# A mixture-of-experts stage: the weights become the moving operand, in float32r high and low parts

## The chip, the cores and the metric

The kernel runs on one core of one Trainium2 chip. The metric is the device time of one execution in microseconds; the time shown is the median of three runs. A core has TensorE (PE: matmul instructions, and PEld: the loads of its stationary operand), VectorE (DVE), ScalarE (ACT), GpSimd (POOL) and SyncE (SP), which here only issues transfers. Each engine takes its own instructions in order, and they wait for one another by semaphores. Transfers are issued from the queues of SP, ACT and POOL and run on 16 DMA engines.

## The reference

One layer of a hybrid streaming encoder for 1024 prompt frames and 64 sample frames, width 1024. Only its last part is touched by the change: each of 1088 tokens picks 2 of 32 experts, and each expert is a gated pair of matmuls and a third one.

```python
def _hier_moe(h, ...):
    ...
    gate = jax.nn.softmax(top_v, axis=-1) * g_w
    eid = grp[:, None] * EXPERTS_PER_GROUP + top_i
    return _grouped_experts(xf, eid, gate, w_gate_e, w_up_e, w_down_e).reshape(B, T, D)

def expert_block(args):
    xblk, e = args
    hdn = jax.nn.silu(xblk @ w_gate_e[e]) * (xblk @ w_up_e[e])
    return hdn @ w_down_e[e]
```

`w_gate_e` and `w_up_e` are 1024 x 512 for each expert, `w_down_e` is 512 x 1024, all float32: 2 MB each.

## The kernel before, in words

The layer runs as a sequence of blocks of code, with all engines meeting between them: `normalize`, `forget_gates`, `attend`, `project`, `recurrent`, `project`, and then `back`: `merge` (output product, second norm, routing logits), `route` (which expert each token takes, and its slot), `experts`, and `combine` (each token gathers its two results). Routing puts the tokens into blocks of up to `CAP` = 96 slots, each block of one expert; with this input there are 32 blocks, and the number of loop passes `n` is read at run time (`passes`), as is each block's expert (`expert_of`).

`experts` works on one block at a time. SP loads the block's 96 rows of x (`load_x`), PE transposes them (`turn_x`, 8 transposes into `e_xT_ps`), DVE copies them to `e_xT`. PE computes gate and up with the weights as the stationary operand (128 x 128) and the 96 tokens as the moving one, 32 matmuls each, so that the result lies with hidden units on partitions. ACT applies silu, DVE multiplies by up and so writes `e_hT`, which is already the stationary operand of the down product; there the weights move, 512 columns at a time. ACT copies `e_y_ps` out and stores y. All this is float32: the trace shows each such matmul as two matmul instructions. There are two buffers of x, gate, up, down and y; `u` is the buffer's number. The expert's gate and up are loaded when the block two earlier has ended its up product (`up_ready`), its down when that block's down product has ended (`y_ready`). The first expert's weights are loaded during `merge`, the second's during `route` (`w.second`).

The other stages (`project`, `attend`, `recurrent`) already use the helper `product`: both operands are split into a float32r high part (a cast on ACT) and a low part (a subtraction on DVE), and three matmuls, high by high, high by low and low by high, take the place of one. `alone` increments a semaphore that nobody waits for; it only stands between two waits.

Of the kernel before, what the change touches and what calls it, by code (L numbers as in the profile page):

```python
# [19 lines left out]
F32 = mybir.dt.float32  # L20
# [108 lines left out]
def normalize(nc, g):  # L129

    with ExitStack() as ctx:
# [11 lines left out]
        sem = g.sem  # L143
# [118 lines left out]
def forget_gates(nc, g):  # L262


    with ExitStack() as ctx:
# [12 lines left out]
        sem = g.sem  # L278
# [478 lines left out]
def attend(nc, g):  # L757
# [45 lines left out]
    with ExitStack() as ctx:  # L803
# [43 lines left out]
        with nc.Block() as block:  # L847
            @block.sync
            def _(sp):
# [24 lines left out]
                load_past_k(0)  # L874
                store_kv(0)
# [444 lines left out]
def merge(nc, g, w, x1, xn2, logits):  # L1320

    R = GROUPS + EXPERTS
    with ExitStack() as ctx:
# [17 lines left out]
        with nc.Block() as block:  # L1341
            @block.sync
            def _(sp):
# [8 lines left out]
                w.load_in(sp, g, 0, 0)  # L1352
                w.load_down(sp, g, 0, 0)
# [84 lines left out]
def route(nc, g, w, xn2, logits, gates, slots, passes, expert_of):  # L1438
# [4 lines left out]
    with ExitStack() as ctx:  # L1443
# [167 lines left out]

class ExpertWeights:

    def __init__(self, nc, g, ctx):
        sb = lambda name, shape: ctx.enter_context(nc.sbuf_tensor("e_" + name, shape, F32))
        self.gate = [sb("gate0", [P, KT, F_EXP])]
        self.up = [sb("up0", [P, KT, F_EXP])]
        self.down = [sb("down0", [P, FT, D])]  # L1620
        self.gate_loaded, self.up_loaded, self.down_loaded = ([g.sem(f"e_{n}_loaded{u}") for u in range(2)]
                                                              for n in ("gate", "up", "down"))

    def second(self, nc, ctx):
        sb = lambda name, shape: ctx.enter_context(nc.sbuf_tensor("e_" + name, shape, F32, side="right"))
        self.gate.append(sb("gate1", [P, KT, F_EXP]))
        self.up.append(sb("up1", [P, KT, F_EXP]))
        self.down.append(sb("down1", [P, FT, D]))

    def load_in(self, sp, g, u, e):  # L1630
        into = lambda w: w[0, bass.ds(e, 1)].rearrange("o (k p) n -> p (o k) n", p=P)
        sp.dma_start(self.gate[u][:, :, :], into(g.w_gate_e)).then_inc(self.gate_loaded[u], 16)
        sp.dma_start(self.up[u][:, :, :], into(g.w_up_e)).then_inc(self.up_loaded[u], 16)

    def load_down(self, sp, g, u, e):
        sp.dma_start(self.down[u][:, :, :], g.w_down_e[0, bass.ds(e, 1)].rearrange("o (k p) n -> p (o k) n", p=P))\
            .then_inc(self.down_loaded[u], 16)


def experts(nc, g, w, passes, expert_of):  # L1640


    with ExitStack() as ctx:
        sb = lambda name, shape, dt=F32: ctx.enter_context(nc.sbuf_tensor("e_" + name, shape, dt))
        xb = [sb(f"x{u}", [CAP, D]) for u in range(2)]
        xT = sb("xT", [P, KT, CAP])
        act_sb = sb("act", [P, FT * CAP])
        hT = sb("hT", [P, FT * CAP])
        y_sb = [sb(f"y{u}", [CAP, D]) for u in range(2)]

        xT_ps = ctx.enter_context(nc.psum_tensor("e_xT_ps", [P, 2, BANK], F32))
        gate_ps = ctx.enter_context(nc.psum_tensor("e_gate_ps", [P, BANK], F32))
        up_ps = ctx.enter_context(nc.psum_tensor("e_up_ps", [P, BANK], F32))
        y_ps = ctx.enter_context(nc.psum_tensor("e_y_ps", [CAP, D], F32))
        sem = lambda name: g.sem("e_" + name)
        x_loaded = [sem(f"x_loaded{u}") for u in range(2)]
        x_turned, xT_ready, gate_ready, up_ready, act_ready, h_ready, y_ready, y_kept = (
            sem("x_turned"), sem("xT_ready"), sem("gate_ready"), sem("up_ready"), sem("act_ready"), sem("h_ready"),
            sem("y_ready"), sem("y_kept"))
        y_stored = [sem(f"y_stored{u}") for u in range(2)]  # L1660
        limits = dict(min_val=EXPERTS // 2, max_val=BLOCKS_MAX // 2)

        with nc.Block() as block:
            @block.sync
            def _(sp):
                n = sp.value_load(passes[0:1, 0:1], **limits)

                def load_x(b, u):
                    sp.dma_start(xb[u][:, :], g.slot_x[bass.ds(b * CAP, CAP), :]).then_inc(x_loaded[u], 16)

                load_x(0, 0)
                load_x(1, 1)
                with sp.Fori(0, n - 1) as i:
                    for u in range(2):
                        b = i * 2 + u
                        e = sp.value_load(expert_of[0:1, bass.ds(b + 2, 1)], min_val=0, max_val=EXPERTS - 1)
# [8 lines left out]
                load_x(n * 2, 0)  # L1685

            @block.tensor
            def _(pe):
                te = nc.tensor

                def turn_x(u):
                    for k in range(KT):
                        last = te.transpose(xT_ps[:, k // 4, (k % 4) * CAP:(k % 4 + 1) * CAP], xb[u][:, k * P:(k + 1) * P],
                                            g.ident[0:CAP, 0:CAP])
                    last.then_inc(x_turned, 1)

                n = pe.value_load(passes[0:1, 0:1], **limits)
                pe.sem_inc(y_kept, 1)
                pe.sem_inc(x_turned, 1)
# [202 lines left out]
```

## Time and profile before

| what | value |
|---|---|
| median of 3 runs (lowest to highest) | 2829.99 us (2828.66 to 2830.87) |
| profiled execution, span from first to last instruction | 2837.0 us |
| profiled execution less the median | 7.0 us |
| PE busy, share of the span | 2443.5 us, 86% |
| DVE, ACT busy | 887.6 us, 640.3 us |
| mean granted TensorE clock | 0.917 |
| moved in all | 376.83 MB |
| gate, up and down weights | 32 loads of 2048 KB each |

The profile is one execution. PE busy adds up the time in which a matmul was under way, and matmuls overlap in their pipeline, so that the time from one start to the next says more than the duration of one. The granted clock 1.00 is 2.4 GHz, 0.50 is 1.2 GHz. Times in the rows are from the start of the span. There is no record of time that lies around the span, so changes are added to the span and the 7.0 us are taken off at the end.

### The profile page before, as it was taken

Reading aid. Unit: us, or ns where it says so; the run is one execution under the profiler, and the core shown is the slowest. Engines: PE = TensorE matmul, PEld = TensorE weight load, DVE = VectorE, ACT = ScalarE, POOL = GpSimd, SP = SyncE. Lnnn points to the kernel's source line nnn. Section 1 sums busy time; section 2 is a strip of 40 time slices with the busy share of each in tenths; the row PEclk is TensorE's granted clock in tenths of the full one; section 3 lists DMA queues with packets and bytes.
Section 4 is the critical chain, followed back from the end, with each engine's and each line's share of the span. In section 5 each row is a group of like instructions: output and inputs, shape, how many; then the busy total and the mean of one; then the engine's idle time right before and its main releaser. Section 6 shows DMA issues by size and latency. Waiting matters only on the chain. (4 is left out here: it accounts for less than half of the span.)

```text
span 2837.0 us, 38540 instructions
## 1 busy us (share of the span) xinstructions
PE 2443.5 (86%) x14272; PEld 2013.2 (71%) x14272; DVE 887.6 (31%) x1415; ACT 640.3 (23%) x1073; POOL 167.9 (6%) x175
## 2 busy tenths in 40 slices
PE   4678979888898998799899579989369999999993
PEld 2666867667686766799788479945258887788772
DVE  5345354544535453211456432111400000000003
ACT  3133222332222321211466321111001100100010
POOL 0111010110101000000111100000100000000002
PEclk9788999999899965899999889999679999999996
DMA  2211120202111010311455431160468888888875
GB/s 89 58 39 32 46 76 1 76 1 76 31 45 54 0 54 8 108 44 30 140 184 161 137 102 44 30 221 0 152 212 326 328 312 317 326 327 325 306 294 200
DMA packets 237268, 376.83 MB, mean 133 GB/s; under 512 B 17840, under 2 KB 125656, under 8 KB 237176
## 3 DMA queue, kind: packets, MB, share of 16 engines
q1 hardware_dynamic: 216008, 302.26, 31.3%
q0 software_dynamic: 17600, 61.18, 6.7%
q10 hardware_dynamic: 3584, 12.58, 1.1%
q14 instruction: 54, 0.44, 0.1%
q8 instruction: 22, 0.36, 0.1%
HBM read 301.60 MB, written 74.39 MB: 133 GB/s over the span
## 5 line engine op out<-in xcount | busy, mean ns | idle before, releaser
L1711 PEld LDWEIGHTS e_gate_ps<-e_xT,e_gate 128*128 128x128 f32 x2048 | 236.3, 194 | 17.1 <-issue 17.1
L1711 PE MATMUL e_gate_ps<-e_xT,e_gate 128*128 128x96 f32 x2048 | 235.7, 276 | 1.1 <-DVE e_xT L1748 1.1
L1711 PE MATMUL e_up_ps<-e_xT,e_up 128*128 128x96 f32 x2048 | 233.9, 275 | 0.0
L1711 PEld LDWEIGHTS e_up_ps<-e_xT,e_up 128*128 128x128 f32 x2048 | 231.3, 192 | 0.0
L1722 PE MATMUL e_y_ps<-e_down,e_hT 128*96 128x512 f32 x512 | 227.4, 597 | 0.0
L1759 DVE TENSOR_TENSOR e_hT<-e_act,e_up_ps 128x384 f32<-128x384 f32 x32 | 17.7, 553 | 649.7 <-PE e_up_ps L1711 649.7
L1248 DVE COPY probsT<-turn_ps 128x512 f32<-128x512 f32 (+4 forms) x232 | 131.5, 567 | 251.5 <-PE turn_ps L1018 228.1
L1038 PEld LDWEIGHTS out_ps<-v_new,probsT 128*128 128x128 f32 x1152 | 162.7, 213 | 61.0 <-DVEq L84 44.2
L101 PE MATMUL proj_ps<-w_qkv_hi,xh 128*128 128x384 f32 x544 | 195.4, 359 | 9.2 <-PEq L285 9.2
L1038 PE MATMUL out_ps<-v_new,probsT 128*128 128x64 f32 x1152 | 183.3, 301 | 20.1 <-DVEq L84 19.0
L1148 ACT ACTIVATE probs_s<-scores,neg_max 128x256 f32<-128x256 f32 (+7 forms) x128 | 95.1, 743 | 447.5 <-DVEq L84 447.1
L103 PE MATMUL proj_ps<-w_qkv_hi,xl 128*128 128x384 f32 x544 | 185.8, 342 | 0.0
L102 PE MATMUL proj_ps<-w_qkv_lo,xh 128*128 128x384 f32 x544 | 185.7, 341 | 0.0
L1722 PEld LDWEIGHTS e_y_ps<-e_down,e_hT 128*96 128x96 f32 x512 | 80.8, 163 | 124.6 <-issue 119.2
L994 PE MATMUL scores<-qkT 65*128 65x512 f32 (+3 forms) x384 | 161.5, 534 | 5.7 <-DVEq L84 4.9
L1018 PE MATMUL turn_ps<-ident,probs_s 128*128 128x128 f32 (+1 forms) x712 | 128.7, 297 | 34.3 <-ACTq L84 26.4
L1234 DVE TENSOR_REDUCE neg_max<-scores 128x1 f32<-128x256 f32 (+7 forms) x128 | 97.0, 758 | 151.5 <-PE scores L996 121.2
L1738 ACT COPY e_y<-e_y_ps 96x1024 f32<-96x1024 f32 x32 | 32.3, 1008 | 462.4 <-PE e_y_ps L1722 462.4
L1387 PE MATMUL m_prod<-m_w_o,mT 128*128 128x512 f32 (+1 forms) x288 | 126.6, 598 | 10.9 <-DMA m_w_o<-w_o 10.9
L1018 PEld LDWEIGHTS turn_ps<-ident,probs_s 128*128 128x128 f32 (+1 forms) x712 | 91.2, 153 | 53.8 <-ACTq L84 38.8
L101 PEld LDWEIGHTS proj_ps<-w_qkv_hi,xh 128*128 128x128 f32 x544 | 105.4, 194 | 10.6 <-issue 9.7
L1387 PEld LDWEIGHTS m_prod<-m_w_o,mT 128*128 128x128 f32 (+1 forms) x288 | 53.0, 187 | 78.9 <-issue 67.7
(344 smaller groups left out, 4113.7 us busy)
## 6 DMA issues: line engine op xcount, KB each, us to landing
e_gate<-w_gate_e SPq DMA_DIRECT2D x32, 2048.0 KB, 9.2
e_up<-w_up_e SPq DMA_DIRECT2D x32, 2048.0 KB, 15.0
e_down<-w_down_e SPq DMA_DIRECT2D x32, 2048.0 KB, 13.5
slot_x<-zrows POOLq DMA_DIRECT2D x48, 440.0 KB, 6.3
e_x<-slot_x SPq DMA_DIRECT2D x33, 384.0 KB, 13.0
w_qkv<-w_in SPq DMA_DIRECT2D x24, 512.0 KB, 9.9
slot_y<-e_y ACTq DMA_DIRECT2D x32, 384.0 KB, 6.2
slot_y<-zrows POOLq DMA_DIRECT2D x24, 352.0 KB, 9.5
```

The costliest lines, as they stand in the source:

```text
L101: nc.tensor.matmul(out, a_hi, b_hi, start=start, stop=False)
L102: nc.tensor.matmul(out, a_hi, b_lo, start=False, stop=False)
L103: return nc.tensor.matmul(out, a_lo, b_hi, start=False, stop=stop)
L994: te.matmul(half(n)[:, c0:c0 + w], qkT[:, h, t * P:(t + 1) * P], qkT[:, 2 + h, c0:c0 + w], start=True, stop=not diagonal)
L1018: last = te.transpose(turn_ps[0:w, bank, s * P:(s + 1) * P], src[:, j * P:j * P + w], g.ident[:, :])
L1038: last = te.matmul(out_ps[:, 0:HD], pt, v_new[:, j, h * HD:(h + 1) * HD], **flags)
L1148: chain(sc.activation(probs[n % 2][:, 0:w], half(n)[:, 0:w], ACT.Exp, bias=neg_max[:, n:n + 1], accum_out=total[:, n:n + 1]), exp_ready)
L1234: chain(v.tensor_reduce(neg_max[:, n:n + 1], half(n)[:, 0:(UNITS[n][1] + 1) * P], X_AXIS, ALU.max, negate=True), max_ready)
L1248: chain(v.tensor_copy(probsT[q % 2][0:rows, 0:len(js) * P], turn_ps[0:rows, m % 2, 0:len(js) * P]), turn_taken[m % 2])
L1387: last = te.matmul(prod[0:rows(t), t % 2, c * BANK:(c + 1) * BANK], g.mT[:, k, t * P:t * P + rows(t)], w_o[:, k, c * BANK:(c + 1) * BANK], ...
L1711: last = te.matmul(out[:, f * CAP:(f + 1) * CAP], weights[u][:, k, f * P:(f + 1) * P], xT[:, k, :], start=(k == 0), stop=(k == KT - 1))
L1722: last = te.matmul(y_ps[:, c * BANK:(c + 1) * BANK], hT[:, f * CAP:(f + 1) * CAP], w.down[u][:, f, c * BANK:(c + 1) * BANK], start=(f == 0 ...
```

## The change

It concerns `experts` and the loads of its weights.

- The tokens become the stationary operand in all three products (96 columns), and the weights the moving one (512 columns at a time). Gate and up then come out with tokens on partitions, so the hidden values are transposed as well (`turn_h`, 4 transposes).
- All products go through `product`, so x, h and every weight are split into high and low float32r parts: the cast on ACT (`high`, `high_x`, `high_h`), the subtraction on DVE (`low`, `low_x`, `low_h`).
- The weights of an expert are six pieces of 128 x 2048 numbers: 0 and 1 are gate, 2 and 3 up, 4 and 5 down. Each has one raw buffer (`e_raw0` to `e_raw5`). Their split parts go through a ring of three pairs of buffers (`w_hi`, `w_lo`). `wh_ready`, `wl_ready` and `w_used` count splits and uses in the order of the ring.
- The engines are shifted against each other: PE does gate and up of block i+1 (`inner`), the transposes of x of block i+2, and the down product of block i (`outer`). ACT and DVE split in that order. x, y, and their semaphores have one buffer instead of two.
- Gate and up pieces are loaded in rows of 4 KB (two rows of the weight for one partition), and the transposes of x take their columns in the matching order. Before, their rows were 2 KB.
- Only one expert's weights are loaded before the stage. Semaphores of the two first blocks of code are given back early and cleared, since more are needed.

```diff
@@ merge, route @@
-                w.load_in(sp, g, 0, 0)
-                w.load_down(sp, g, 0, 0)
+                for c in range(PIECES):
+                    w.load(sp, g, c, 0)
...
-                w.load_in(sp, g, 1, 1)
-                w.load_down(sp, g, 1, 1)
@@ attend, SP @@
+                for done in g.early:
+                    sp.sem_clear(done)
@@ ExpertWeights @@
+PIECES, PIECE, RING = 6, 2048, 3
+        self.raw = [ctx.enter_context(nc.sbuf_tensor(f"e_raw{c}", [P, PIECE], F32)) for c in range(PIECES)]
+    def load(self, sp, g, c, e):
+        half = slice(c % 2 * 2, c % 2 * 2 + 2)
+        if c < 4:
+            w = (g.w_gate_e, g.w_up_e)[c // 2]
+            src = w[0, bass.ds(e, 1)].rearrange("o (a p b) n -> p (o a) (b n)", p=P, b=2)[:, half, :]
+        else:
+            src = g.w_down_e[0, bass.ds(e, 1)].rearrange("o (a p) n -> p (o a) n", p=P)[:, half, :]
+        sp.dma_start(self.raw[c][:, :].rearrange("p (a n) -> p a n", a=2), src).then_inc(self.loaded[c], 16)
@@ experts, SP @@
-                with sp.Fori(0, n - 1) as i:
-                    for u in range(2):
-                        b = i * 2 + u
...
-                        sp.wait_ge(x_turned, b + 2)
-                        load_x(b + 2, u)
-                        sp.wait_ge(up_ready, b + 1)
-                        w.load_in(sp, g, u, e)
-                        sp.wait_ge(y_ready, b + 1)
-                        w.load_down(sp, g, u, e)
+                with sp.Fori(0, n * 2 - 1) as i:
+                    e = sp.value_load(expert_of[0:1, bass.ds(i + 1, 1)], min_val=0, max_val=EXPERTS - 1)
+                    sp.wait_ge(x_turned, i + 1)
+                    alone(sp, g)
+                    load_x(i + 1)
+                    for c in range(PIECES):
+                        split = i * PIECES + (c + 1 if c < 4 else c + 1 + PIECES)
+                        sp.wait_ge(wh_ready, split)
+                        sp.wait_ge(wl_ready, split)
+                        alone(sp, g)
+                        w.load(sp, g, c, e)
@@ experts, PE @@
+                def piece(c, u, at):
+                    pe.wait_ge(wh_ready, at + 1)
+                    pe.wait_ge(wl_ready, at + 1)
+                    alone(pe, g)
+                    for r in range(4):
+                        cols = slice(r * BANK, (r + 1) * BANK)
+                        if c < 4:
+                            k, last_k = c % 2 * 4 + r, KT - 1
+                            out, parts = (gate_ps, up_ps)[c // 2][:, :], (x_hi[:, k, :], x_lo[:, k, :])
+                        else:
+                            k, last_k = c % 2 * 2 + r // 2, FT - 1
+                            out, parts = y_ps[:, r % 2 * BANK:(r % 2 + 1) * BANK], (h_hi[:, k, :], h_lo[:, k, :])
+                        last = product(nc, out, parts, (w_hi[u][:, cols], w_lo[u][:, cols]), k == 0, k == last_k)
+                    last.then_inc(w_used, 1)
...
+                    piece(0, 0, b * PIECES)
+                    if later:
+                        turn_h(b - 1)
+                    piece(1, 1, b * PIECES + 1)
+                    piece(2, 2, b * PIECES + 2)
+                    piece(3, 0, b * PIECES + 3)
...
+                with pe.Fori(0, n * 2 - 1) as i:
+                    inner(i + 1, True)
+                    turn_x(i + 2)
+                    outer(i, 1, i * PIECES + PIECES + 4)
+                turn_h(n * 2 - 1)
+                outer(n * 2 - 1, 0, n * (2 * PIECES))
@@ experts, ACT @@
+                def step(b, later):
+                    at = b * PIECES
+                    high(0, 0, b, at)
+                    high(1, 1, b, at + 1)
+                    high(2, 2, b, at + 2)
+                    if later:
+                        keep_y(b - 2, at)
+                    high_h(b - 1)
+                    high(3, 0, b, at + 3)
+                    silu(b)
+                    if later:
+                        store_y(b - 2)
+                    high(4, 1, b - 1, at + 4)
+                    high(5, 2, b - 1, at + 5)
+                    high_x(b + 1)
@@ experts, DVE @@
+                with dve.Fori(0, n * 2 - 1) as i:
+                    at = i * PIECES + PIECES
+                    low(0, 0, at)
+                    low(1, 1, at + 1)
+                    low(2, 2, at + 2)
+                    low_h(i)
+                    low(3, 0, at + 3)
+                    low(4, 1, at + 4)
+                    low(5, 2, at + 5)
+                    hidden(i + 1)
+                    low_x(i + 2)
```

On SP's queue, in the loop of the stage, these rows stood before for one block (the first number is the line; `e_x0` is x, 0 the buffer):

```order
L1669 ISA [waits e_x_turned]
L1669 DMA e_x0<-slot_x 96x1024
L1679 REGISTER_ALU
L1632 ISA [waits e_up_ready]
L1632 DMA e_gate0<-w_gate_e 128x8x512
L1633 DMA e_up0<-w_up_e 128x8x512
L1636 DMA e_down0<-w_down_e 128x4x1024 [waits e_y_ready]
```

The same place now, one pass of the loop, which is one block:

```order
L1663 DMA e_x<-slot_x 96x1024
L1674 ISA
L1630 ISA [waits e_wh_ready,e_wl_ready]
L1630 DMA e_raw0<-w_gate_e 128x2x1024
L1674 REGISTER_ALU
L1630 ISA [waits e_wh_ready,e_wl_ready]
L1630 DMA e_raw1<-w_gate_e 128x2x1024
...
L1630 DMA e_raw2<-w_up_e 128x2x1024 [waits e_wh_ready,e_wl_ready]
...
L1630 DMA e_raw3<-w_up_e 128x2x1024 [waits e_wh_ready,e_wl_ready]
...
L1630 DMA e_raw4<-w_down_e 128x2x1024 [waits e_wh_ready,e_wl_ready]
...
L1630 DMA e_raw5<-w_down_e 128x2x1024 [waits e_wh_ready,e_wl_ready]
```

Each load waited for a product of PE; now it waits for both splits of what its buffer held, and x of the next block stands behind `e_raw5`.

On PE, in the loop, between the up product of one block and the down product, there stood:

```order
L1711 MATMUL e_up_ps<-e_xT,e_up 128x96 [waits e_up_loaded0]
L1711 MATMUL e_up_ps<-e_xT,e_up 128x96 x31
L1693 MATMUL e_xT_ps<-ident,e_x 128x96 [waits e_x_loaded1]
L1693 MATMUL e_xT_ps<-ident,e_x 128x96 x7
L1722 MATMUL e_y_ps<-e_down,e_hT 96x512 [waits e_y_kept,e_down_loaded0,e_h_ready]
L1722 MATMUL e_y_ps<-e_down,e_hT 96x512 x7
```

There stands now:

```order
L103 MATMUL e_up_ps<-e_w_hi,e_xT_lo 96x512
L1687 ISA
L1691 MATMUL e_xT_ps<-ident,e_x 128x96 [waits e_x_loaded]
L1691 MATMUL e_xT_ps<-ident,e_x 128x96 x7
L1702 ISA [waits e_hh_ready,e_hl_ready,e_y_kept]
L101 MATMUL e_y_ps<-e_w_hi,e_hT_hi 96x512 [waits e_wh_ready,e_wl_ready]
L102 MATMUL e_y_ps<-e_w_lo,e_hT_hi 96x512
L103 MATMUL e_y_ps<-e_w_hi,e_hT_lo 96x512
```

The transposes of x keep their place between up and down. They were those of the next block, they are now those of the block two ahead of the one whose down product follows, and they wait for x in its only buffer.

## Rows read from the trace of the kernel before

**Rows 1.** Page, part 1: busy us (share of the span) xinstructions

```profile
PE 2443.5 (86%) x14272; PEld 2013.2 (71%) x14272; DVE 887.6 (31%) x1415; ACT 640.3 (23%) x1073; POOL 167.9 (6%) x175
```

**Rows 2.** Page, part 5, PE in the stage: xcount | busy us, mean ns | idle

```profile
L1711 PE MATMUL e_gate_ps<-e_xT,e_gate 128*128 128x96 f32 x2048 | 235.7, 276 | 1.1 <-DVE e_xT L1748 1.1
...
L1722 PE MATMUL e_y_ps<-e_down,e_hT 128*96 128x512 f32 x512 | 227.4, 597 | 0.0
```

**Rows 3.** Timeline, both ends of the stage: start us, us, engine, line

```profile
2073.24 6.36 SPq L1669 DMA_DIRECT2D e_x<-slot_x  x3
...
2780.56 7.11 PE L1722 MATMUL e_y_ps<-e_down,e_hT 128*96 128x512 f32 x16
```

**Rows 4.** Timeline of PE, one block

```profile
2303.14 7.28 PE L1711 MATMUL e_gate_ps<-e_xT,e_gate 128*128 128x96 f32 x64
2310.25 7.31 PE L1711 MATMUL e_up_ps<-e_xT,e_up 128*128 128x96 f32 x64
2317.40 0.82 PE L1693 MATMUL e_xT_ps<-ident,e_x 96*128 96x96 f32 x8
2318.21 7.11 PE L1722 MATMUL e_y_ps<-e_down,e_hT 128*96 128x512 f32 x16
...
2325.15 1.03 PE L1711 MATMUL e_gate_ps<-e_xT,e_gate 128*128 128x96 f32 x8
```

**Rows 5.** Window over that block: us, PE busy, clock, DMA share, GB/s

```profile
2303.10:2325.10 22.00, 22.00 (x153) 1.00 0.87 323
```

**Rows 6.** Waits of SP's queue in the stage: us, times, longest

```profile
SPq L1632 <- PE e_up_ps L1711: 379.8, 30, 17.7
SPq L1636 <- PE e_y_ps L1722: 195.8, 30, 6.5
```

**Rows 7.** Windows with full DMA engines; last: clock, DMA share, GB/s

```profile
2326.00:2330.00 4.00, 1.00 1.05 389
2330.00:2334.00 4.00, 1.00 1.02 403
...
1862.00:1866.00 4.00, 4.00 (x11) 1.00 1.03 410
```

**Rows 8.** Window over float32r products of 364 columns: us, PE busy (xinstructions), clock

```profile
1190.00:1290.00 100.00, 100.00 (x603) 1.00 0.15 42
```

**Rows 9.** Groups of ACT and DVE, by form

```profile
L1115 ACT CAST w_qkv_hi<-w_qkv 128x3072 fp32r<-128x3072 f32 x7 | 19.2, 2737 | 0.0
L690 ACT CAST pa_wg_hi<-pa_w 128x1024 fp32r<-128x1024 f32 x8 | 8.3, 1039 | 18.3 <-DMA pa_w<-w_in 18.3
L1738 ACT COPY e_y<-e_y_ps 96x1024 f32<-96x1024 f32 x32 | 32.3, 1008 | 462.4 <-PE e_y_ps L1722 462.4
L722 DVE TENSOR_TENSOR pa_wg_lo<-pa_w,pa_wg_hi 128x1024 fp32r<-128x1024 f32 x8 | 9.8, 1225 | 79.5 <-ACT pa_wg_hi L690 79.5
L345 DVE TENSOR_TENSOR wf_lo<-w_f,wf_hi 128x128 fp32r<-128x128 f32 x1 | 0.3, 292 | 6.0 <-ACT wf_hi L332 6.0
L1759 DVE TENSOR_TENSOR e_hT<-e_act,e_up_ps 128x384 f32<-128x384 f32 x32 | 17.7, 553 | 649.7 <-PE e_up_ps L1711 649.7
```

**Rows 10.** Landing of e_x (33 loads), and PE's first transposes of it

```profile
DMA to landing us min/median/max: 3.4/13.0/14.4
...
2077.54 1.54 PE L1693 MATMUL e_xT_ps<-ident,e_x 96*128 96x96 f32 x8 [48.73 <-DMA e_x<-slot_x]
```

**Rows 11.** PE back from idle time: timeline with the idle time, windows

```profile
1355.86 0.67 PE L101 MATMUL ux_ps<-xh,r_wx_hi 128*128 128x364 f32 x1 [7.88 <-DVE r_wx_lo L563]
...
1358.46 0.48 PE L103 MATMUL ux_ps<-xh,r_wx_lo 128*128 128x364 f32 x1
1358.76 0.34 PE L101 MATMUL ux_ps<-xh,r_wx_hi 128*128 128x364 f32 x1
...
1660.69 0.67 PE L101 MATMUL pr_proj_ps<-pr_b_hi,pr_wp_hi 128*128 128x364 f32 x1 [9.09 <-DVE pr_b_lo L751]
...
1660.70:1666.00 5.30, 5.30 (x17) 0.50 0.00 0
```

More of the change, by code:

```diff
@@ L1609, in _ @@
                 chain(v.tensor_copy(expert_of[:, :], table_f[:, :]))
+PIECES, PIECE, RING = 6, 2048, 3
 class ExpertWeights:
     def __init__(self, nc, g, ctx):
[L1617 to L1637, printed above, removed]
+        self.raw = [ctx.enter_context(nc.sbuf_tensor(f"e_raw{c}", [P, PIECE], F32)) for c in range(PIECES)]
+        self.loaded = [g.sem(f"e_loaded{c}") for c in range(PIECES)]
+    def load(self, sp, g, c, e):
[6 more added lines that the diff above has]
+        sp.dma_start(self.raw[c][:, :].rearrange("p (a n) -> p a n", a=2), src).then_inc(self.loaded[c], 16)
 def experts(nc, g, w, passes, expert_of):
@@ L1695, in turn_x, with turn_h @@
                     last.then_inc(x_turned, 1)
+                def turn_h(b):
+                    pe.wait_ge(h_ready, b + 1)
+                    alone(pe, g)
+                    for f in range(FT):
+                        last = te.transpose(hT_ps[:, f * CAP:(f + 1) * CAP], h_sb[:, f * P:(f + 1) * P], g.ident[0:CAP, 0:CAP])
+                    last.then_inc(h_turned, 1)
+                def piece(c, u, at):
+                    pe.wait_ge(wh_ready, at + 1)
+                    pe.wait_ge(wl_ready, at + 1)
+                    alone(pe, g)
+                    for r in range(4):
[8 more added lines that the diff above has]
+                    last.then_inc(w_used, 1)
@@ L1741, in _, with high, high_x @@
-                for u in range(2):
-                    act.wait_ge(y_stored[u], n * 16 + 16)
+                sc = nc.scalar
+                def high(c, u, b, at, ringed=True):
+                    act.wait_ge(w.loaded[c], b * 16 + 16)
+                    if ringed:
+                        act.wait_ge(w_used, at + 1)
+                    alone(act, g)
+                    sc.copy(w_hi[u][:, :], w.raw[c][:, :]).then_inc(wh_ready, 1)
+                def high_x(b):
+                    act.wait_ge(x_turned, b + 1)
+                    sc.copy(x_view(x_hi), xT_ps[:, :, 0:4 * CAP]).then_inc(xh_ready, 1)
@@ new lines, in high_h, with silu, keep_y @@
+                def high_h(b):
+                    act.wait_ge(h_turned, b + 1)
+                    sc.copy(h_view(h_hi), hT_ps[:, 0:FT * CAP]).then_inc(hh_ready, 1)
+                def silu(b):
+                    act.wait_ge(w_used, b * PIECES + RING + 2)
+                    sc.activation(act_sb[:, :], gate_ps[:, :], ACT.Silu).then_inc(act_ready, 1)
+                def keep_y(b, used):
+                    act.wait_ge(w_used, used + RING)
+                    act.wait_ge(y_stored, b * 16 + 32)
+                    alone(act, g)
+                    sc.copy(y_sb[:, :], y_ps[:, :]).then_inc(y_kept, 1)
@@ new lines, in _ @@
+                n = act.value_load(passes[0:1, 0:1], **limits)
+                act.sem_inc(y_stored, 32)
+                high_x(0)
+                for c in range(3):
+                    high(c, c, 0, c, ringed=False)
+                high(3, 0, 0, 3)
+                silu(0)
+                high_x(1)
+                act.wait_ge(wh_ready, 4)
+                act.sem_inc(wh_ready, 2)
+                step(1, False)
+                with act.Fori(0, n * 2 - 2) as i:
+                    step(i + 2, True)
@@ new lines, in _ @@
+                low_x(0)
+                for c in range(3):
+                    low(c, c, c, ringed=False)
+                low(3, 0, 3)
+                hidden(0)
+                low_x(1)
+                dve.wait_ge(wl_ready, 4)
+                dve.sem_inc(wl_ready, 2)
+                with dve.Fori(0, n * 2 - 1) as i:
[9 more added lines that the diff above has]
+                    low_x(i + 2)
@@ L1847, in layer, with early_sem @@
     g.sem = lambda name: ctx.enter_context(nc.semaphore(name))
+    g.early, early = [], ExitStack()
+    def early_sem(name):
+        g.early.append(early.enter_context(nc.semaphore(name)))
+        return g.early[-1]
+    g.early_sem = early_sem
     g.slots_cleared = g.sem("slots_cleared")
```

154 lines of the change are left out of this document (80 added, 74 removed).

## The prediction

> **What bounds the kernel now.** I read the page first: PE 86% busy, the other engines far less [rows 1]. The costliest groups are matmuls of the expert stage [rows 2]. The stage lasts from the issue of the first e_x load at 2073.2 us to its last matmul at 2787.7 [rows 3], 714.5 us for 32 blocks. Then the timeline of PE for one block: gate 7.1, up 7.15, transposes 0.8, down 6.9, next gate, 22.0 us with no gap [rows 4]. The window over it says PE busy 22.00 of 22.00 us at granted clock 1.00, and DMA 0.87 of its engines' time [rows 5]. SP shows the other side: its queue waits for PE, 380 us for the up product and 196 us for the down product [rows 6]. So PE bounds, and transfers end just in time. Saturated, the DMA engines moved 389 to 410 GB/s [rows 7]; I use 400.
>
> **The change, by each engine's work in a block.** PE: 6 pieces of 12 matmuls of 512 columns. The trace has no such matmul with 96 stationary columns; the nearest is the float32r product of 364 columns, 603 in 100 us of a full engine, 165.8 ns each [rows 8], 0.456 ns a column, so 233 ns for 512. The lower bound is one of the two passes of the float32 down product: 16 matmul instructions of 512 in 6.94 us are 0.434 us each, two passes, 217 ns [rows 4]. I take 233, being the same data type: a piece is 2.80 us. With 8 transposes (0.8) and 4 (0.4): 6 x 2.80 + 1.2 = 18.0 us. ACT: casts to float32r took 1039 ns for 1024 columns and 2737 for 3072 [rows 9], so 1.9 us for 2048; six are 11.3, and x, h, silu and y (0.8, 0.5, 0.6, 1.0; y as now, the others estimated by their columns) make 14.3 [rows 9]. DVE: 1225 ns for 1024 and 292 for 128 [rows 9], so 2.3 us for 2048; six are 13.8, x, h and the product 2.2 (768, 384 and 512 columns; 0.55 now for 384), together 16 [rows 9]. DMA: 6.29 MB of weights and twice 0.39 MB are 7.08 MB, 17.7 us at 400 GB/s. By work alone every engine is under 22.0. That says nothing yet of the order.
>
> **The order, which decides.** SP issues strictly in turn: x(i+1), pieces 0 to 3 of block i+1, then pieces 4 and 5 of block i+1. The last two overwrite the down halves of block i, and those are split only at the end of ACT's and DVE's next step, step(i+1). Behind them on SP's queue stand x(i+2) and pieces 0 to 3 of block i+2, whose buffers have long been free. PE in turn has the transposes of x(i+2) in front of both down pieces of block i. So every turn of the loop has this ring, with T the end of DVE's split of piece 5:
> 1. T to the start of the transposes. SP wakes (0.15) and issues piece 5, then x. A lone e_x load of 0.39 MB landed 3.4 us after its issue [rows 10], 1.0 of that transfer, so 2.4 is fixed. Piece 5 (1.05 MB) takes 2.6, x behind it 1.0; PE starts some 0.2 to 0.4 later. 6.5 us.
> 2. Transposes 0.8 and the two down pieces 5.6: 6.4 us. But PE has then been idle over 8 us. After idle times of 7.9 and 9.1 us it came back at granted clock 0.50, with starts 303 ns apart instead of 166, for 2.9 us in the first case and 5.3 in the second [rows 11]. I take 4 us, which cost 4 x (1 - 166/303) = 1.8. 8.2 us.
> 3. Next block: piece 0, four transposes of h, piece 1: 2.8 + 0.4 + 2.8, and 0.1 to hand over: 6.1 us. Its splits are ready: piece 0 lands 2.6 us after x, cast and split take 4.3, less than leg 2's 8.2.
> 4. Silu waits for piece 1. Hand-over 0.2, silu 0.6, issue of y 0.3, cast of piece 4 1.9, then DVE splits 4 and 5 one behind the other, 4.6, and 0.2 of hand-overs: 7.8 us. Pieces 2 and 3 (5.6) lie beside it.
> Sum: 6.5 + 8.2 + 6.1 + 7.8 = **28.6 us a turn** against 22.0. Of it PE works 18.0, loses 1.8 to the clock and waits 8.8, all in front of the transposes.
>
> There are 31 turns: 31 x 28.6 = 886.6. Ahead of them: x arrives as now and PE starts 4.3 us after its issue [rows 3, 10], transposes 1.5, cast and split of x 1.8, of piece 0 4.3, four pieces 11.2 with a cold start 1.8, transposes 0.8: 25.7. The first turn is about 7 longer, for block 1's x and piece 0 are cast and split only while PE waits. Behind them h is turned, cast and split and two pieces run, 7.5. Together 926.8, so 212.3 more than 714.5. Against its own span that is 2837.0 + 212.3 = 3049.3; the runs' median lies 7.0 below that span: 3042.
>
> What stays at nothing: route no longer loads a second expert, 6.3 MB that lay beside its work; its pieces are loaded in block 0, and the 7 us above pay for that. The 31 semaphore clears on SP at the start of attention stand on a queue that is idle for most of that stage. Copying y takes 1.0 us of ACT between the casts of pieces 2 and 3, where ACT waits for PE in any case; without that wait it would cost 31 us. Gate and up in 4 KB rows are the same bytes in half the packets; what that gives to the rate is in leg 1 alone, 3.6 us long, and a rate of 410 instead of 400 would take 0.1 off it.
>
> The Trainium skill, "DMA: Bandwidth & Descriptors", section "Where 436 GB/s comes from", says that between HBM and SBUF the HBM share of a core, some 358 GB/s, binds. The trace differs, with 389 to 410 [rows 7], so the row decides; by the page's figure leg 1 would be 0.4 longer, and the time 13 us longer, 3055.
>
> **The rivals.**
> A, the other side: SP's order doesn't bind, since the splits of the down halves come a block earlier than I read, and PE sets the pace at 18.0 and 0.4 of hand-overs: 32 x (18.4 - 22.0) = -115, 2715 us. For it: every engine's work is below 22.0. Against it: the counts that SP waits for are those of the next step. It decides where PE waits less than 22.0 - 18.0 = 4.0 us a block; I have 8.8. Chance 0.05.
> B: transfers of one queue don't keep their order, or x slips ahead of piece 5. Then x lands 2.6 us earlier, but piece 0 lands at T + 9.1 and is split at 13.5, past PE's 12: a turn of 27.4, 3005 us. For it: nothing that I see. Against it: e_x lands 13.0 us after its issue in the median, and 3.4 when alone [rows 10], as a queue in order makes it. Chance 0.07.
> C: PE stays at the slow clock all through. 303 ns for 364 columns are 427 for 512 [rows 11], its pieces are then 12 x 0.427 = 5.1 us, leg 2 is 11.4, leg 3 11.0: a turn of 36.7, 3293 us. For it: every turn has the idle time that brought the clock down. Against: 20 us of unbroken work follow, and the clock came back within 5.3 us in both cases [rows 11]. The Trainium skill, "TensorE: Matmul & The Clock Gate", section "HAM oscillation — how this bites in real kernels", describes a kernel that waits for DMA ahead of each group of matmuls and runs every group cold; that is rival C. Chance 0.05.
>
> **How the numbers follow.** The ring as summed has 0.80; A, B, C as above; 0.03 is left for a wait that I don't see, of either sign. Bounds of the forecast itself: the matmul at 217 ns takes 0.19 off each of four pieces, -24 us; the slow time at 2.9 or 5.3 us, -15 or +18; casts and splits of 2048 columns a tenth of a microsecond either way, three in leg 4, 9; semaphore hand-overs, some ten a turn of which I counted 0.8 us, up to 0.7 more, +22. All low 2994, all high 3091. That with B is the range, 2985 to 3095. The kernel's three runs lie within 0.08% of each other, so 0.2% is about what can be told from no change. Faster by over 0.2%: A, 0.05. Same 0.01, slower 0.94.
>
> **What would show it.** The wait of PE for DMA at e_x in front of its transposes, about 8.8 us, 31 times, the longest wait of PE; e_x issued 1 to 1.5 us after piece 5, both within 2 us after DVE's last split; SP waiting for DVE's split of the down halves some 20 us a block; granted clock 0.50 for about 4 us after each wait; the float32r product of 512 columns 233 ns apart; DMA share in the stage near 0.65, with a hole of some 8 us. The forecast is wrong if PE waits less than 4 us a block, if a turn is bound by piece 0's split, or if the clock doesn't return.

## The result, and the profile after

| | median (lowest to highest) | runs |
|---|---|---|
| before | 2829.3 us (2827.2 to 2830.9) | 4 |
| after | 3070.3 us (3062.6 to 3077.0) | 4 |

The ratio is 1.085, interval 1.083 to 1.087: 241 us or 8.5% slower. The forecast was 3042 us, 212 us slower, range 2985 to 3095. The profiled execution of after took 3062.6 us, the lowest of its four, with a span of 3061.1 us.

The page of after, its span and first two parts:

```profile
span 3061.1 us, 36873 instructions
...
PE 2373.5 (78%) x12096; PEld 1893.3 (62%) x12096; DVE 1339.4 (44%) x1639; ACT 1025.7 (34%) x1315; POOL 168.0 (5%) x175
...
PE   4599988989989878989985998916667667676672
...
DVE  4435445455454532115652111135555555555553
...
PEclk9798998998999669999997999957788788888885
...
DMA  2212021120210111125553105034666766656666
```

In the last 13 slices, the expert stage, no engine is near full: PE mostly 6 to 7 tenths, DVE 5, DMA 5 to 7, and PE's clock is below full too. PE has less work than before [rows 1] and the kernel is slower; so it is a chain of waits. The windows of after, first 500 us of the stage, then a stretch with PE idle and two from the work behind it (us; busy of PE, PEld, DVE, ACT, POOL in the first two and of PE alone in the last two; clock, DMA share, GB/s):

```profile
2100.00:2600.00 500.00, 344.16 (x1441) 241.28 (x1441) 267.61 (x155) 242.48 (x173) 0.00 (x0) 0.82 0.64 240
...
2518.80:2525.60 6.80, 0.00 (x0) 0.01 (x1) 0.55 (x1) 0.00 (x0) 0.00 (x0) 0.68 1.03 390
...
2526.00:2531.00 5.00, 5.00 (x18) 0.50 1.02 408
...
2532.00:2536.00 4.00, 4.00 (x19) 1.00 0.77 307
```

Against 22.00 of 22.00 us of PE and 0.87 of the DMA engines [rows 5], both are now at two thirds. In part they take turns: the DMA engines are full while PE is idle and for some 8 us behind it, and then nearly still while PE goes on with gate and up (share 0.21 from 2534 to 2545). The waits of after in the stage name the two ends of that (us, times, longest):

```profile
PE e_xT_ps L1691 <- DMA e_x<-slot_x: 282.9, 31, 10.3
...
SPq L93 <- DVE e_w_lo L1836: 749.4, 66, 23.8
```

PE waits 31 times for x, 282.9 / 31 = 9.1 us each. SP's queue waits 749 us for DVE's splits, 24 us a block in all (66 waits), where it waited for PE before [rows 6]. The timeline of PE over one turn and the start of the next (start, us):

```profile
2508.08 0.49 PE L1698 MATMUL e_hT_ps<-ident,e_h 96*128 96x96 f32 x4
...
2516.53 0.40 PE L103 MATMUL e_up_ps<-e_w_hi,e_xT_lo 128*96 128x512 f32 x1
2525.62 1.53 PE L1691 MATMUL e_xT_ps<-ident,e_x 96*128 96x96 f32 x8 [8.70 <-DMA e_x<-slot_x]
2526.85 0.72 PE L101 MATMUL e_y_ps<-e_w_hi,e_hT_hi 128*96 128x512 f32 x1
...
2528.22 0.63 PE L101 MATMUL e_y_ps<-e_w_hi,e_hT_hi 128*96 128x512 f32 x1
2528.65 0.63 PE L102 MATMUL e_y_ps<-e_w_lo,e_hT_hi 128*96 128x512 f32 x1
...
2531.80 0.39 PE L101 MATMUL e_y_ps<-e_w_hi,e_hT_hi 128*96 128x512 f32 x1
2532.03 0.39 PE L102 MATMUL e_y_ps<-e_w_lo,e_hT_hi 128*96 128x512 f32 x1
...
2534.57 0.39 PE L101 MATMUL e_gate_ps<-e_w_hi,e_xT_hi 128*96 128x512 f32 x1
```

SP's queue and DVE in the same stretch:

```profile
2516.68 2.57 SPq L1630 DMA_DIRECT2D e_raw<-w_down_e  x2
2520.49 0.34 SPq L1663 DMA_DIRECT2D e_x<-slot_x  x1
2521.18 1.09 SPq L1630 DMA_DIRECT2D e_raw<-w_gate_e  x2
2522.52 0.99 SPq L1630 DMA_DIRECT2D e_raw<-w_up_e  x2
...
2514.26 4.50 DVE L1836 TENSOR_TENSOR e_w_lo<-e_raw,e_w_hi 128x2048 fp32r<-128x2048 f32 x2 [0.88 <-PE e_up_ps L103]
```

The chain is read across the two. DVE ends the split of piece 5, the second of the two in that row, at 2518.76 (T in the prediction). SP, which stood behind them, issues x at 2520.49. x lands and PE starts at 2525.62, 5.1 us after that issue. All of its loads of a turn, pieces 4 and 5, x and pieces 0 to 3, leave within 7 us, and then the queue stands still again. The two down matmuls at 2528 start 0.43 us apart, those at 2532 start 0.23 apart: PE has come back at the slow clock, and the windows above have it, 0.50 from 2526 to 2531 and 1.00 from 2532.

### The profile page after: what moved, and what is told of

It is laid out like the page before. It is cut to its first block and busy times, and to the rows that moved or that the text cites. A ratio compares the mean times of both kernels' runs of the same rounds, so it can differ in the third digit from the quotient of the medians.

```text
span 3061.1 us, 36873 instructions
## 1 busy us (share of the span) xinstructions
PE 2373.5 (78%) x12096; PEld 1893.3 (62%) x12096; DVE 1339.4 (44%) x1639; ACT 1025.7 (34%) x1315; POOL 168.0 (5%) x175
## 5 line engine op out<-in xcount | busy, mean ns | idle before, releaser
L1836 DVE TENSOR_TENSOR e_w_lo<-e_raw,e_w_hi 128x2048 fp32r<-128x2048 f32 x192 | 437.0, 2291 | 140.7 <-ACT e_w_hi L1763 115.0
L1763 ACT CAST e_w_hi<-e_raw 128x2048 fp32r<-128x2048 f32 x192 | 366.5, 1911 | 92.8 <-PE e_y_ps L103 69.3
L1691 PE MATMUL e_xT_ps<-ident,e_x 96*128 96x96 f32 x264 | 49.9, 368 | 330.2 <-DMA e_x<-slot_x 330.2
L1691 PEld LDWEIGHTS e_xT_ps<-ident,e_x 96*128 96x128 f32 x264 | 41.5, 223 | 344.4 <-issue 344.3
L1840 DVE TENSOR_TENSOR e_xT_lo<-e_xT_ps,e_xT_hi 128x768 fp32r<-128x768 f32 x33 | 31.6, 957 | 315.4 <-ACT e_xT_hi L1767 315.4
L1767 ACT CAST e_xT_hi<-e_xT_ps 128x768 fp32r<-128x768 f32 x33 | 26.4, 801 | 415.0 <-PE e_xT_ps L1691 415.0
L101 PE MATMUL e_y_ps<-e_w_hi,e_hT_hi 128*96 128x512 f32 x256 | 125.6, 490 | 2.4 <-DVE e_hT_lo L1844 2.4
L102 PE MATMUL e_y_ps<-e_w_lo,e_hT_hi 128*96 128x512 f32 x256 | 120.2, 470 | 0.0
L103 PE MATMUL e_y_ps<-e_w_hi,e_hT_lo 128*96 128x512 f32 x256 | 116.9, 456 | 0.0
L101 PE MATMUL e_gate_ps<-e_w_hi,e_xT_hi 128*96 128x512 f32 x256 | 104.2, 407 | 10.4 <-DVE e_w_lo L1836 10.4
```

The source lines that it names most:

```text
L101: nc.tensor.matmul(out, a_hi, b_hi, start=start, stop=False)
L102: nc.tensor.matmul(out, a_hi, b_lo, start=False, stop=False)
L103: return nc.tensor.matmul(out, a_lo, b_hi, start=False, stop=stop)
L1763: sc.copy(w_hi[u][:, :], w.raw[c][:, :]).then_inc(wh_ready, 1)
L1836: v.tensor_tensor(w_lo[u][:, :], w.raw[c][:, :], w_hi[u][:, :], ALU.subtract).then_inc(wl_ready, 1)
```

## The experiments

The theory is the ring of the prediction: SP's loads stand behind the late splits of pieces 4 and 5, and on top of the wait comes the slow clock. Rivals for it: the clock is the real cost; the order on PE is; the longer rows matter; only x is in the way. Ratios are to the kernel before; its median was 2827.7 us beside the first four, 2828.5 beside the next four, 2830.0 beside the last.

**1. x ahead of pieces 4 and 5.** The load of x is moved forward on SP, to where only pieces 0 to 3 stand before it.

```diff
+                sp.wait_ge(x_turned, 1)
+                alone(sp, g)
+                load_x(1)
...
-                    sp.wait_ge(x_turned, i + 1)
-                    alone(sp, g)
-                    load_x(i + 1)
                     for c in range(PIECES):
+                        if c == 4:
+                            sp.wait_ge(x_turned, i + 2)
+                            alone(sp, g)
+                            load_x(i + 2)
                         split = i * PIECES + (c + 1 if c < 4 else c + 1 + PIECES)
```

> SP issues x of the next block between pieces 3 and 4 instead of behind piece 5; all else as in the change. The theory of the ring (SP's order holds PE up): PE's wait for x in front of the transposes, 9.0 us a block, falls under 1 us, but piece 0 still stands behind piece 5 in SP's queue. The ring then runs: start and fixed cost 2.6, pieces 5 and 0 on the DMA engines 5.2, cast and split of piece 0 4.3, piece 0, transposes of h, piece 1 6.1, silu to DVE's split of piece 5 7.8: 26.2 us a turn, up to 28.0 if PE still comes back at the slow clock; measured is 29.2. So 2975 to 3035 us. The rival (the loss lies in the work itself, three float32r matmuls for one and the splits, not in the order): no change, 3060 to 3080.

3052.4 us, ratio 1.078 (1.075 to 1.080): 18 us better than the change, above the range expected (2975 to 3035). Timeline of PE and of ACT:

```profile
2500.58 1.08 PE L1692 MATMUL e_xT_ps<-ident,e_x 96*128 96x96 f32 x8
...
2516.01 0.71 PE L101 MATMUL e_gate_ps<-e_w_hi,e_xT_hi 128*96 128x512 f32 x1 [8.79 <-ACT e_w_hi L1764]
...
2511.54 1.90 ACT L1764 CAST e_w_hi<-e_raw 128x2048 fp32r<-128x2048 f32 x1 [9.04 <-DMA e_raw<-w_gate_e]
```

The transposes of x no longer wait, and the wait stands, as long as ever, at the next thing that comes through the same queue: piece 0, whose buffer had been free for half a block. In this turn it was issued at 2504.41 and cast from 2511.54, 7.1 us later. So x is only the first of the loads behind the late ones. I had counted piece 0 at 7.8 us after the last split; in this turn it was 9.0, and the slow clock came on top, now on the matmuls behind piece 0. The turn took 29.1 us in the mean.

**2. SP in the order of the splits.** x and pieces 0 to 3 of a block are now issued ahead of pieces 4 and 5 of the block before it.

```diff
-                    load_x(i + 1)
-                    for c in range(PIECES):
-                        split = i * PIECES + (c + 1 if c < 4 else c + 1 + PIECES)
...
+                with sp.Fori(0, n * 2 - 2) as i:
+                    inward, down = expert(i + 2), expert(i + 1)
+                    load_next_x(i + 1)
+                    load_pieces(range(4), i + 1, inward)
+                    load_pieces((4, 5), i + 1, down)
```

> SP issues the loads in the order in which ACT and DVE split: x of block j+1, pieces 0 to 3 of block j+1, then pieces 4 and 5 of block j. No load stands behind a wait for a later split. The theory of the ring: no wait for DMA is left, PE sets the pace with 16.8 us of matmuls and 1.2 of transposes and some hand-overs, 18.0 to 18.8 us a block, DMA needs 17.7: 32 x (18.4 - 29.2) = -346, 2700 to 2760 us, 3 to 4.5% under the kernel before. The rival (work or DMA rate is what makes the stage slower): it stays at 22 us a block or more, over 2830 us.

2742.8 us, ratio 0.969 (0.9675 to 0.971): faster than before by 3.1%, and 328 us better than the change, with the same work on every engine. The window of this kernel, columns as the first above:

```profile
2200.00:2600.00 400.00, 383.80 (x1771) 268.49 (x1770) 329.61 (x192) 296.05 (x212) 0.00 (x0) 1.00 1.02 375
```

PE 96%, clock 1.00, and the DMA engines full. The transposes show a turn of 19.0 us, with no wait in front:

```profile
2501.07 1.17 PE L1707 MATMUL e_xT_ps<-ident,e_x 96*128 96x96 f32 x8
...
2520.09 1.08 PE L1707 MATMUL e_xT_ps<-ident,e_x 96*128 96x96 f32 x8
```

7.08 MB in 19.0 us are 373 GB/s, the rate that the window shows: the transfers now bound this stage, by a little. The turns themselves show how: from 2108 to 2252 they take 17.9 us, with PE busy all the time (140.00 of 140.00 us from 2110) and the DMA engines already at 375 GB/s. 7.08 MB in 17.9 us would be 395 GB/s, so the loads fall behind, and once their lead is used up the turns take 18.2 to 19.7 us, with ACT's casts waiting for loads. The mean of 30 turns is 18.8.

**3. The transposes of x behind the down product.** On PE only.

```diff
                     inner(i + 1, True)
-                    turn_x(i + 2)
                     outer(i, 1, i * PIECES + PIECES + 4)
+                    turn_x(i + 2)
```

> SP's order as in the change, but PE makes the transposes of x of the block two ahead behind the two down pieces instead of ahead of them. The theory of the ring: the down pieces run beside the wait for x, PE's wait for x falls to some 3 us, but then the cast and split of x (1.8) and of piece 0 (4.3) lie on the ring in place of the down pieces: 6.5 to x, 1.0, 1.8, 4.3, 0.2, then 6.1 and 7.8 make 27.7 us, with 1.8 more where PE comes back at the slow clock: 3025 to 3085 us, little moved. The theory that only PE's place for the transposes is to blame: the wait is gone and the stage goes to about 20 us a block, 2780 us.

3102.6 us, ratio 1.097 (1.095 to 1.099): 32 us worse than the change and above the range (3025 to 3085). Timeline of PE:

```profile
2481.21 1.53 PE L1691 MATMUL e_xT_ps<-ident,e_x 96*128 96x96 f32 x8 [3.92 <-DMA e_x<-slot_x]
...
2488.31 0.71 PE L101 MATMUL e_gate_ps<-e_w_hi,e_xT_hi 128*96 128x512 f32 x1 [5.56 <-ACT e_w_hi L1763]
```

The one wait has split in two, for x and for the split of piece 0, which needs x and its queue as well. So PE's place for the transposes is not the cause. The clock was low for 13.7 us in most turns, with two holes in it instead of one; in the change it was mostly 10.2.

**4. PE kept busy in the hole.** 30 matmuls of 480 columns, 6.7 us, whose result nobody uses, ahead of `turn_x`.

```diff
                     inner(i + 1, True)
+                    for _ in range(30):
+                        te.matmul(idle_ps[:, 0:480], x_hi[:, 0, :], x_hi[:, 0:5, :].rearrange("p k c -> p (k c)")[:, 0:480],
+                                  start=True, stop=True)
                     turn_x(i + 2)
```

> As the change, but PE runs 30 float32r matmuls of 480 columns (6.6 us) on old data into an unused bank ahead of the transposes of x, in the time in which it waits. Their result is not used. The theory of the ring: the wait stays but the clock doesn't fall; transposes and two down pieces take 6.4 us instead of 8.95, and then the split of piece 0, which ends 0.6 us later than that, binds, so 1.9 us a turn less: 3010 us, 2990 to 3025. If the slow clock cost nothing: 3070. If the added matmuls delay the transposes: over 3070.

3076.4 us, ratio 1.087 (1.084 to 1.090): no gain, where 2990 to 3025 was expected. The timeline shows why:

```profile
2522.95 6.71 PE L1751 MATMUL e_idle_ps<-e_xT_hi 128*96 128x480 f32 x30
2532.40 1.52 PE L1692 MATMUL e_xT_ps<-ident,e_x 96*128 96x96 f32 x8 [2.74 <-DMA e_x<-slot_x]
2533.63 0.72 PE L101 MATMUL e_y_ps<-e_w_hi,e_hT_hi 128*96 128x512 f32 x1
```

A hole of 2.7 us is left, and the transposes behind it take 1.52 us as at the slow clock. Not every turn is like this one: the holes left were 2.2 to 4.7 us long, and in nine of the 31 turns the transposes still ran at full speed, 1.17 us, with the slow clock mostly coming in the matmuls behind them. In the mean the matmuls of a turn stood at the slow distance for 2.9 us, as in the change, and x landed 5.9 us after its issue instead of 5.3. This told nothing of what the clock is worth.

**5. Pieces ahead, x still behind.** Run 2's order, but x behind pieces 4 and 5 as in the change.

```diff
                     inward, down = expert(i + 2), expert(i + 1)
-                    load_next_x(i + 1)
                     load_pieces(range(4), i + 1, inward)
                     load_pieces((4, 5), i + 1, down)
+                    load_next_x(i + 1)
```

> The other half of the order: pieces 0 to 3 of block j+1 are issued ahead of pieces 4 and 5 of block j, as in the second experiment, but x still stands behind piece 5 as in the change. The ring over x is whole: 2.6 + 3.6 + 0.3 to the transposes, transposes and down pieces with the slow clock 9.0, 6.1, 7.8, so 29 us a turn and no gain, 3050 to 3090 us. If instead the late pieces 0 to 3 are what costs and x only happened to be the last to come, the stage falls by some 9 us a block to 20: 2760 us. Together with the first experiment (x ahead alone, 3052) this tells whether the two late loads are two costs that add up, each some 170 us, or one wait that either is enough to cause.

3121.2 us, ratio 1.104 (1.101 to 1.106): worse than the change by 51 us, and above the range (3050 to 3090). The wait of PE in 550 us of the stage:

```profile
PE e_xT_ps L1707 <- DMA e_x<-slot_x: 200.3, 18, 12.0
```

11.1 us a turn. x landed 8.3 us after its issue in the median. Piece 3 now goes out some 3 us ahead of piece 4, and the DMA engines were at 1.00 before piece 5 was issued; that this is the whole delay is my reading and not shown. With runs 1 and 2 that fills the square: neither moved 3070, x alone 3052, pieces alone 3121, both 2743. The two moves are worth little or less than nothing apart and 328 us together, since either load that stays behind the late splits is enough to close the ring.

**6. PE kept busy, 40 matmuls.** As run 4, 8.9 us.

> As the fourth experiment, with 40 idle matmuls (8.9 us) in place of 30, which is as long as PE's wait. With 30 a hole of 3 us was left and the clock still fell. Now the clock stays at 1.00, transposes and the two down pieces take 6.4 us instead of 9.0, and the split of piece 0 ends 0.6 us after them: a turn of 27.6 to 28.2, 3015 to 3045 us, where now and then the idle matmuls end after x and take back up to 0.5. That would put the clock's part of the loss at some 40 us. If the slow clock hides behind other waits: 3070.

3037.9 us, ratio 1.0755 (1.072 to 1.079), as expected (3015 to 3045).

```profile
2505.55 8.89 PE L1751 MATMUL e_idle_ps<-e_xT_hi 128*96 128x480 f32 x40
2515.21 1.17 PE L1692 MATMUL e_xT_ps<-ident,e_x 96*128 96x96 f32 x8 [0.77 <-DMA e_x<-slot_x]
```

and in its window:

```profile
2200.00:2600.00 400.00, 383.49 (x1732) 271.71 (x1731) 219.57 (x126) 197.17 (x140) 0.00 (x0) 0.98 0.67 247
```

PE looks full, 96%, while the DMA share stays at 0.67: the ring is closed as before and only its clock is repaired. That gained 32 us by the medians and 25 between the profiled executions, 0.7 us a turn (28.45 in the mean instead of 29.18), less than leg 2 loses. Two things take the rest. Leg 2 of the ring (transposes and down pieces) came down from 8.4 to 7.1 us in the mean and not to 6.4, since now piece 0 binds it: in this turn DVE ends its split at 2522.07, PE goes on at 2522.17. And leg 1 went up from 7.3 to 7.8, since x landed 5.9 us after its issue in the median instead of 5.3. So 32 us is what keeping the clock up brought in all, and not the whole price of the slow clock.

**7. Run 2 with gate and up in rows of 2 KB,** as the kernel before has them. The transposes of x take their columns in the plain order again.

```diff
         if c < 4:
             w = (g.w_gate_e, g.w_up_e)[c // 2]
-            src = w[0, bass.ds(e, 1)].rearrange("o (a p b) n -> p (o a) (b n)", p=P, b=2)[:, half, :]
+            rows = slice(c % 2 * 4, c % 2 * 4 + 4)
+            src = w[0, bass.ds(e, 1)].rearrange("o (k p) n -> p (o k) n", p=P)[:, rows, :]
```

> The second experiment with gate and up loaded in rows of 2 KB again (and the transposes of x in the plain order). In the second experiment the DMA engines were busy all the time and moved 375 GB/s, so the rate sets the pace. A packet of 2 KB took 84 ns and one of 4 KB 160, so gate and up take 5% longer: 4.19 MB of 7.08, 0.57 us a block, 18 us: 2760 us. If rows of 2 KB cost more beside other work, up to 1.5 us a block, 2790. If the row length doesn't matter: 2743.

2765.7 us, ratio 0.976 (0.973 to 0.979), six executions from 2749 to 2772: 23 us more than run 2, near the 2760 expected. Its window:

```profile
2200.00:2600.00 400.00, 360.47 (x1679) 247.86 (x1678) 312.23 (x180) 279.03 (x200) 0.00 (x0) 1.00 1.04 355
```

355 GB/s in place of 375, in one of the slower of the six, 2770. So the longer rows are worth 0.7% by the two ratios (0.8% by the times), in a kernel that transfers bound.

**8. Before, with gate and up in rows of 4 KB.**

```diff
-        into = lambda w: w[0, bass.ds(e, 1)].rearrange("o (k p) n -> p (o k) n", p=P)
+        into = lambda w: w[0, bass.ds(e, 1)].rearrange("o (a p b) n -> p (o a) (b n)", p=P, b=2)
```

> One part of the change alone: the kernel before, with gate and up loaded in rows of 4 KB and the transposes of x in the matching order; float32 matmuls and the two buffers stay. PE is busy all through the stage in the kernel before and waits for no load, so fewer packets change nothing: 2829, within 0.2%. The DMA share in the stage falls from 0.87 by 2 to 4 hundredths. If transfers had held PE up somewhere: up to 20 us faster.

2828.6 us, ratio 1.0005 (0.999 to 1.002), as expected. The share of the DMA engines falls from 0.87 to 0.85 and PE, which bounds, sees none of it.

**9. Run 2 with all weights in rows of 8 KB.**

```diff
-        half = slice(c % 2 * 2, c % 2 * 2 + 2)
...
+        w = (g.w_gate_e, g.w_up_e, g.w_down_e)[c // 2]
+        src = w[0, bass.ds(e, 1)].rearrange("o (a p b) n -> p (o a) (b n)", p=P, b=4 if c < 4 else 2)[:, c % 2, :]
```

> The second experiment (SP in the order of the splits) with rows of 8 KB: each piece is one run of 8 KB for a partition, and the transposes of x and h take their columns in the matching order. In the second experiment the DMA engines are busy throughout the stage (share 1.02, 375 GB/s) and a 4 KB packet takes 162 ns in the median, 179 in the mean, so the pace is theirs. If the step from 2 to 4 KB (2766 to 2743 us) goes on, because a packet has a fixed part (84 ns for 2 KB, 160 for 4 KB: 8 ns), 8 KB saves 4 ns in 160 on the weights, 0.4 us a block, 13 us: 2730. If the mean of 179 is contention by other traffic, the row length changes nothing: 2743. If the queue cuts rows into 4 KB packets: 2743 as well, and the packets tell.

2744.2 us, ratio 0.970 (0.968 to 0.9715), the same as run 2, at 374 GB/s; 2730 was the forecast if longer rows went on helping, 2743 if not. Past 4 KB the rows gave nothing more.

## Why the prediction was right, point by point

**What bounds, and that work alone says nothing.** Right. Every engine's work was under 22.0 us and the turn took 29.2. Run 2 is the proof in the other direction: the same work in another order of one queue took 18.8 a turn.

**The matmul of 512 columns, the casts and splits.** Right: starts are 0.232 us apart (23 of them from 2511.19 to 2516.53), forecast 0.233. The page of after, for ACT and DVE, forecast 1.9 and 2.3 us:

```profile
L1836 DVE TENSOR_TENSOR e_w_lo<-e_raw,e_w_hi 128x2048 fp32r<-128x2048 f32 x192 | 437.0, 2291 | 140.7 <-ACT e_w_hi L1763 115.0
L1763 ACT CAST e_w_hi<-e_raw 128x2048 fp32r<-128x2048 f32 x192 | 366.5, 1911 | 92.8 <-PE e_y_ps L103 69.3
...
L1691 PE MATMUL e_xT_ps<-ident,e_x 96*128 96x96 f32 x264 | 49.9, 368 | 330.2 <-DMA e_x<-slot_x 330.2
```

**The ring, leg by leg,** in the turn shown above and the step before it:

| leg | forecast | this turn | from | mean of the stage |
|---|---|---|---|---|
| 1, T to transposes | 6.5 | 6.86 | 2518.76 to 2525.62 | 7.3 |
| 2, transposes and down pieces | 8.2 | 8.95 | 2525.62 to 2534.57 | 8.4 |
| 3, piece 0, h, piece 1 | 6.1 | 5.90 | 2534.57 to 2540.47 | |
| 4, silu to T | 7.8 | 7.57 | 2511.19 to 2518.76 | |
| 2 to 4 | 22.1 | 22.42 | | 21.9 |
| turn | 28.6 | 29.28 | | 29.2 |

The mean of a turn is that from the first of the 31 waits (2116.79) to the last (2992.24), 875.45 us over 30 turns.

- Leg 1 is the term that was mis-sized, by 0.8 in the mean. SP issued x 1.73 us after T, which the forecast has about so. But PE started 5.59 us behind that issue in the mean of the 31, from 5.13 to 6.79, and the forecast had about 5 for it. The next turn shows the far end: T and the issues lie as in this one, the transposes come at 2556.53, 6.79 us after x's issue at 2549.74, and the turn takes 30.9. I had summed a queue that hands over its 1 MB and 0.4 MB one behind the other at 400 GB/s, with no spread. The landings say where it went: piece 5 landed 5.4 us after its issue in the mean (5.1 to 6.4) where 2.6 + 2.4 = 5.0 were counted, and x 1.6 us behind piece 5 (1.1 to 3.0) where 1.0 was counted; PE then started within some 0.2 us, under the 0.2 to 0.4 counted. Piece 4 is a load that the sum left out: it is issued 2.2 us ahead of piece 5 and its 1 MB takes 2.6 us at 400 GB/s, so it should hold piece 5 up by some 0.4 us. That is an estimate; no run separates it.
- Leg 2: in this turn 8.95 - 6.4 = 2.5 us were lost to the clock, against 1.8, and PE was slow for 5.9 us. Such turns mostly alternate with shorter ones: in the 31 turns the slow distance ended 3.0 to 6.0 us behind PE's return, 4.6 in the mean, where I had 4. In the mean leg 2 lost 8.4 - 6.4 = 2.0. The transposes run slow as well, 1.2 us from first to next instead of 0.8.
- Legs 3 and 4 came out 0.2 under each, so that part of what leg 1 cost more was made up: by luck, the turn is off by 0.6 and not by 1.0.

**The sum.** From the first issue of x (2065.19) to the last matmul's end (3010.1) are 944.9 us; the forecast was 926.8, and 714.5 before [rows 3]. Of the 18 us, the 30 turns between first and last wait have 875.5 - 858.0 = 17.5; head, first turn and tail together came to 69.4 against 68.8. The stage began 8.0 us earlier than before [rows 3], of which 7.3 stood already at the start of `merge` (1838.8 after, 1846.1 before); it ended 1.7 us longer before the end of the span. 230.4 - 8.0 + 1.7 = 224.1, the difference of the spans. So the 7.0 us by which the profiled execution of before lay over its median, taken off in the forecast, did not come again here: 7.3 of them are gone before the stage.

**What is left.** 3070.3 is 28 us over the forecast of 3042.3. The stage explains 18. Of the other 10, the largest part is that the profiled execution of after was its quickest, 7.7 us under the median; 1.5 is the difference between the time of an execution and its span, which the forecast did not have, and 0.7 comes from the two ends: 1.7 more behind the stage, less 1.0 since it began 8.0 us earlier where 7.0 had been taken off. Why the executions of after spread over 14 us is open: the first four of before spread over 4, but its later ones over 5 to 15.

**The edits costed at nothing.** The longer rows: right, run 8 moves nothing, and run 7 shows the 0.7% that they give where transfers bound. They do not matter for the result of this change. Copying y: nothing waits for it. ACT copies y from 2536.66 to 2537.66 and then still waits 0.22 us for the transposes of h. The clears of semaphores: at the start of `merge` the execution of after is 7.3 us ahead of that of before, which was some 7 slow, so nothing of them shows. The second expert's load: head, first turn and tail came out as counted.

**The rivals.** A, the order does not bind: excluded, PE waits 9.1 us a turn. But its number, 2715, is near what run 2 reached once the order was repaired, 2743. Of the 28 us between, 12 are the DMA engines, 18.8 us a turn in the mean instead of 18.4; the rest lies in the head and the tail of the stage, which A did not count. B, the queue is not in order: excluded, x landed 1.1 to 3.0 us behind piece 5 in each of the 31 turns. Run 1 comes near to B's order of x made by hand: B's turn was 27.4 us, it took 29.1, since piece 0 landed 1.2 us later than I had counted and the slow clock remained. C, slow all through: excluded, the matmuls are 0.23 us apart again 6 us behind a wait at the latest. The Trainium skill, "TensorE: Matmul & The Clock Gate", section "HAM oscillation — how this bites in real kernels", has the slow start of every group behind a DMA wait, and that much agrees with this trace: 31 waits, 31 slow starts. The page's kernel had groups of about 2 us; here 20 us of work follow each wait and most of them run at 1.00, and keeping the clock up through the waits brought 32 us of 3070 (run 6).

**What stays open.** Why the 1 MB of piece 0 behind piece 5 lands about 1 us later than a queue in order would have it (run 1; piece 4 may explain 0.4 of it, as in leg 1), and why x lands later where the rest of the schedule shifts: 5.3 us after its issue in the change, 5.9 in runs 4 and 6, 8.3 in run 5. Of run 5 the amount, 31 us over the range, is not settled, only the side. Whether a second buffer of x, or of the late pieces, would also open the ring was not tried.

## What to carry to other kernels

A queue that issues loads in program order must follow the order in which their buffers come free; one load that waits for a late step holds up all those behind it, and moving some of them ahead of it is worth nothing until the last one that the ring needs is moved. When no engine is full by its work, sum the ring of one turn, leg by leg, from the late split to the next one, and don't compare busy times: the sum was 2% off here, the busy times had the wrong sign. A hole of 9 us in front of TensorE cost more than its length here, some 2 us each, since the work behind it started at the slow clock, but repairing the clock without the hole gave a tenth of what repairing the order gave.

## What the hardware showed that was not expected

- Idle matmuls for 6.7 us of a wait of some 9 us did not keep TensorE's clock up: in the turn shown 2.7 us of idleness were left and the next work began slow (run 4; 2.2 to 4.7 us left in its turns, and the matmuls at the slow distance as long as in the change). 8.9 us, with 0.8 us left in the turn shown, mostly did (0.98 over 400 us, run 6).
- The rate of the DMA engines: 390 to 408 GB/s in short stretches of after (5 to 7 us), 373 to 375 over 400 us with every engine at work (runs 2 and 9). In run 2 a packet of 4 KB took 162 ns in the median and 179 in the mean.
- Packets of 2, 4 and 8 KB took 88, 162 and 313 ns in the median (runs 7, 2 and 9): twice the bytes, nearly twice the time, so that longer rows gave 0.7% from 2 to 4 KB and nothing from 4 to 8.
- Float32r matmuls of 512 columns over 96 stationary ones start every 0.232 us, 0.453 ns a column. A float32 product of that size was two instructions of 0.434 us [rows 4], so the three float32r matmuls that take its place cost 0.70 us instead of 0.87.
- The time at the slow clock behind these waits of 9 us was not the same each time but mostly changed to and fro, near 3.0 to 3.9 us in one turn and 5 to 6 in the next.
